# One of the weight sums of a Strassen-form feed-forward: a subtraction on VectorE in place of an accumulating transfer

## What was changed

The third sum s3 is no longer accumulated by a transfer. VectorE computes it as the second sum minus the block that is loaded for "q". s1 is w10 + w11, s2 is s1 + w00, and so s2 - w11 is w00 + w10, which is s3. The host stores four blocks for each group and not five, since w00 is no longer needed in the slot of "b"; the accumulating transfer of s1 reads the fourth block. The load of the slot of "b" is half as long. The fourth sum s4 overwrites s2 in place, and so it now waits for s3; in VectorE's order both sums stand behind the low half of "q", where s4 alone stood before it.

```diff
         for e in range(2):
             q = place[f, G, e]
             slot_free(sp, q)
-            sp.dma_start(stage[:, q % NSTAGE, 0:2 * n], w[:, 2 * n * e:2 * n * (e + 1)]).then_inc(loaded[q % NSTAGE], 16)
+            sp.dma_start(stage[:, q % NSTAGE, 0:(2 - e) * n], w[:, 2 * n * e:n * (e + 2)]).then_inc(loaded[q % NSTAGE], 16)
...
-        sp.dma_start(a22_buf[G % 2][:, 0:n], w[:, 4 * n:5 * n]).then_inc(st_a22[G % 2], 16)
+        sp.dma_start(a22_buf[G % 2][:, 0:n], w[:, 3 * n:4 * n]).then_inc(st_a22[G % 2], 16)
...
-    pool.dma_start(stage[:, q % NSTAGE, n:2 * n], group_source(f, G)[:, 4 * n:5 * n],
+    pool.dma_start(stage[:, q % NSTAGE, n:2 * n], group_source(f, G)[:, 3 * n:4 * n],
                    accum_op=ALU.add).then_inc(st_s1_in[G % 2], 16)
-def sum_s3(f, G):
-    n, q = group_kp(G) * P, place[f, G, 1]
-    pool.wait_ge(loaded[q % NSTAGE], 16 * (q // NSTAGE + 1))
-    pool.dma_start(stage[:, q % NSTAGE, n:2 * n], group_source(f, G)[:, n:2 * n],
-                   accum_op=ALU.add).then_inc(st_s3_in[G % 2], 16)
...
-            act.wait_ge((st_s1_in if name == "a" else st_s3_in)[G % 2],
-                        16 * (before(f, NG // 2) + G // 2 + 1))
+            if name == "a":
+                act.wait_ge(st_s1_in[G % 2], 16 * (before(f, NG // 2) + G // 2 + 1))
+            else:
+                act.wait_ge(st_s3, before(f, NG) + G + 1)
...
+    def sum_s3(G):
+        n, q = group_kp(G) * P, place[f, G, 1]
+        dve.wait_ge(st_a22[G % 2], 16 * (before(f, NG // 2) + G // 2 + 1))
+        dve.wait_ge(st_s2, before(f, NG) + G + 1)
+        dve.tensor_tensor(stage[:, q % NSTAGE, n:2 * n], s2_buf[G % 2][:, 0:n], a22_buf[G % 2][:, 0:n],
+                          ALU.subtract).then_inc(st_s3, 1)
     def sum_s4(G):
         n, q = group_kp(G) * P, place[f, G, 1]
         dve.wait_ge(loaded[q % NSTAGE], 16 * (q // NSTAGE + 1))
         dve.wait_ge(st_lo, split_of(f, "s2", G))
+        dve.wait_ge(st_s3, before(f, NG) + G + 1)
...
     part_lo("s2", 0)
+    sum_s3(0)
     sum_s4(0)
...
         if G + 1 < NG:
             part_lo("s2", G + 1)
-            sum_s4(G + 1)
...
         if G < NG:
             part_lo("q", G)
+        if G + 1 < NG:
+            sum_s3(G + 1)
+            sum_s4(G + 1)
...
-    return np.concatenate([block[0, 0], block[1, 0], block[0, 1], block[0, 0], block[1, 1]], axis=1)
+    return np.concatenate([block[0, 0], block[1, 0], block[0, 1], block[1, 1]], axis=1)
```

More of the change, by code:

```diff
@@ L384, in build @@
         st_s1_in = [sem("st_s1_in0"), sem("st_s1_in1")]
-        st_s3_in = [sem("st_s3_in0"), sem("st_s3_in1")]
+        st_s3 = sem("st_s3")
         st_s4 = sem("st_s4")
@@ L871, in sum_s1 @@
                 pool.wait_ge(loaded[q % NSTAGE], 16 * (q // NSTAGE + 1))
-                pool.dma_start(stage[:, q % NSTAGE, n:2 * n], group_source(f, G)[:, 4 * n:5 * n],
+                pool.dma_start(stage[:, q % NSTAGE, n:2 * n], group_source(f, G)[:, 3 * n:4 * n],
                                accum_op=ALU.add).then_inc(st_s1_in[G % 2], 16)
-            def sum_s3(f, G):
-                n, q = group_kp(G) * P, place[f, G, 1]
-                pool.wait_ge(loaded[q % NSTAGE], 16 * (q // NSTAGE + 1))
-                pool.dma_start(stage[:, q % NSTAGE, n:2 * n], group_source(f, G)[:, n:2 * n],
-                               accum_op=ALU.add).then_inc(st_s3_in[G % 2], 16)
             def ffn(f, n_norm):
                 sum_s1(f, 0)
-                sum_s3(f, 0)
                 sum_s1(f, 1)
-                sum_s3(f, 1)
                 for G in range(NG):
@@ L890, in ffn @@
                         sum_s1(f, G + 2)
-                        sum_s3(f, G + 2)
                 for k in range(KD):
```

## The computation

```python
D_MODEL, D_FF, SEQ = 1024, 2816, 512

def swiglu(h, w_gu, w_down):
    g, u = jnp.split(h @ w_gu, 2, axis=-1)
    return (jax.nn.silu(g) * u) @ w_down
...
        h = modulate(rms_norm(x, norm_g[i, 2]), sh2, sc2)
        x = x + 0.5 * g2 * swiglu(h, ffn_w_gu[i, 1], ffn_w_down[i, 1])
```

## Baseline

| | |
|---|---|
| median of 3 runs | 2807.55 us (2794.46 to 2811.48) |
| profiled execution | 2811.35 us, span 2809.7 us |
| TensorE (PE) busy | 2717.4 us, 97% |
| VectorE (DVE) busy | 1961.8 us, 70% |
| ScalarE (ACT) busy | 1236.9 us, 44% |
| GpSimd (POOL) busy | 403.0 us, 14% |
| bytes moved | 382.82 MB, 136 GB/s on average |
| chain that ended last | PE 83%, DVE 9%, ACT 3%, issue 3% |

### Profiler output for the unedited kernel

How to read it: one execution, slowest core, us unless ns; L and a number is a source line. 1 busy time by engine, 2 the same in 40 slices (tenths; PEclk the granted TensorE clock), 3 DMA queues, 4 the chain that set the end, 5 groups by cost and what they waited for, 6 DMA issues and landing times.

```text
span 2809.7 us, 49345 instructions
## 1 busy us (share of the span) xinstructions
PE 2717.4 (97%) x19483; PEld 2337.9 (83%) x19483; DVE 1961.8 (70%) x3036; ACT 1236.9 (44%) x2061; POOL 403.0 (14%) x504
## 2 busy tenths in 40 slices
PE   8999888999999999999999999999999999999998
PEld 7855777887888878888889999899998866799997
DVE  4587553666777555555359888798897876498886
ACT  3355443333333233222255455564554265464553
POOL 1000110112000111011121111211112300211111
PEclk8899999999999999999999999999999999999999
DMA  6331000674222555556437777477674310277673
GB/s 239 113 99 63 6 3 10 216 234 135 96 98 92 178 165 180 187 198 192 130 92 180 184 170 182 122 180 186 174 179 116 110 33 29 72 185 181 170 182 91
DMA packets 133114, 382.82 MB, mean 136 GB/s; under 512 B 16432, under 2 KB 26416, under 8 KB 132784
## 3 DMA queue, kind: packets, MB, share of 16 engines
q1 hardware_dynamic: 82480, 256.22, 27.8%
q0 software_dynamic: 50432, 123.76, 20.2%
HBM read 376.77 MB, written 2.10 MB: 135 GB/s over the span
## 4 chain that ended last, share of the span: by engine, by line
PE 83%; DVE 9%; ACT 3%; issue 3%; POOL 1%; DMA 1%; SPq 0%; POOLq 0%; DVEq 0%; ACTq 0%
PE psum L2594 12%; PE psum L2596 12%; PE psum L2595 12%; PE psum L2755 9%; PE psum L2757 9%; PE psum L2756 9%; DVE w_lo L1712 2%; PE psum L2882 1%; PE psum L2884 1%; PE psum L2883 1%; PE psum L3385 1%; PE psum L3396 1%; POOL rexp L803 1%; DVE hid_lo L1819 1%; PE psum L2857 1%
## 5 line engine op out<-in xcount | busy, mean ns | idle before, releaser
L1569 DVE TENSOR_TENSOR w_lo<-stage,w_hi 128x1024 fp32r<-128x1024 f32 (+2 forms) x261 | 297.7, 1141 | 326.5 <-ACT w_hi L935 326.4
L935 ACT ACTIVATE w_hi<-stage 128x1024 fp32r<-128x1024 f32 (+2 forms) x261 | 258.5, 991 | 508.0 <-PE psum L2596 460.4
L2594 PE MATMUL psum<-h_hi,w_hi 128*128 128x512 f32 (+1 forms) x1064 | 417.7, 393 | 3.5 <-DVE w_lo L1569 2.6
L2595 PE MATMUL psum<-h_lo,w_hi 128*128 128x512 f32 (+1 forms) x1064 | 416.1, 391 | 0.0
L2596 PE MATMUL psum<-h_hi,w_lo 128*128 128x512 f32 (+1 forms) x1064 | 416.0, 391 | 0.0
L2755 PE MATMUL psum<-h_hi,w_hi 128*128 128x256 f32 x960 | 270.1, 281 | 7.1 <-DVE w_lo L1712 7.1
L2757 PE MATMUL psum<-h_hi,w_lo 128*128 128x256 f32 x960 | 268.7, 280 | 0.0
L2756 PE MATMUL psum<-h_lo,w_hi 128*128 128x256 f32 x960 | 268.3, 280 | 0.0
L1048 ACT ACTIVATE w_hi<-stage 128x1024 fp32r<-128x1024 f32 (+1 forms) x192 | 192.9, 1005 | 149.0 <-PE psum L2757 124.5
L2755 PE MATMUL psum<-hid_hi,w_hi 128*128 128x256 f32 x840 | 238.3, 284 | 11.2 <-issue 10.7
L1712 DVE TENSOR_TENSOR w_lo<-stage,w_hi 128x1024 fp32r<-128x1024 f32 (+1 forms) x192 | 221.5, 1154 | 34.2 <-ACT w_hi L1048 32.7
(11 more groups left out here) (521 smaller groups left out, 6345.9 us busy)
## 6 DMA issues: line engine op xcount, KB each, us to landing
stage<-in_up SPq DMA_DIRECT2D x208, 512.0 KB, 4.1
mod_w<-in_mod_w POOLq DMA_DIRECT2D x144, 512.0 KB, 4.0
stage<-in_up POOLq DMA_DIRECT2D x120, 256.0 KB, 4.3
stage<-in_down SPq DMA_DIRECT2D x40, 512.0 KB, 4.2
stage<-in_down SPq DMA_DIRECT2D x48, 384.0 KB, 3.5
mod_w<-in_up SPq DMA_DIRECT2D x60, 256.0 KB, 3.9
stage<-in_down SPq DMA_DIRECT2D x32, 448.0 KB, 3.4
stage<-in_w_in SPq DMA_DIRECT2D x24, 512.0 KB, 3.4
```

The source lines that it names most:

```text
L935: act.activation(w_hi[:, c % 2, 0:kt * cols], stage[:, at % NSTAGE, 0:kt * cols], ACT.Copy).then_inc(hi_done, 1)
L1569: dve.tensor_tensor(w_lo[:, c % 2, 0:kt * cols], stage[:, place[c] % NSTAGE, 0:kt * cols], w_hi[:, c % 2, 0:kt * cols].bitcast(F32), ALU.s ...
L2594: pe.matmul(dst, wh[:, n], a_hi[:, k], start=start and n == 0, stop=False)
L2595: pe.matmul(dst, wh[:, n], a_lo[:, k], start=False, stop=False)
```

## A guess before measuring

The prediction took TensorE to set the pace, VectorE closest behind: 6 us for 60 up groups plus 2 us for stage starts less 2 us at down-round openings, +6 us, so 2814 us, 8 times in 10 between 2799 and 2836 us.

## Timing with the edit

The edit cost 1.4% of the run time.

The kernel became slower: 2845.7 us median (2833.66 to 2848.53, 4 runs) against 2808.89 us before (4 runs), a ratio of 1.0143 with a 95% interval of 1.0105 to 1.0182, about 37 to 40 us. The forecast was 2814 us, with a range that ended at 2836 us. Single executions of one kernel fall into two groups some 14 us apart, and in the traces that difference lies ahead of the first changed stage (its second sum starts at about 1459 or 1474 us), so the lengths of the changed stages compare more finely in the traces than the medians do.

A forecast was written before the change was run, and what follows sets the result against it.

The forecast's parts named there:

- Much of its idle time of about 0.6 us a group is waiting for ScalarE's rounded copies, and a VectorE that runs later finds these ready.: Up groups: VectorE's waits for ScalarE would give way, so 9.44 us of VectorE work just fits a 9.55 us group.
- about 9.55 us: Feed-forward stages of the second block: the time a steady up group takes TensorE, which was said to set the pace.
- busy time of 8.75 us: Up groups before the change: VectorE's busy time, about 8.75 us of a 9.55 us group.
- The size of the operation: One subtraction on VectorE takes 0.69 us, like the existing 128x512 sums; 96 groups make about 62 us of new work.
- The down groups: Down groups: VectorE busy 8.38 us of 10; no added time was forecast within these groups.
- credited the transfers with nothing: Removed accumulating transfers, their GpSimd issues and the doubled block's bytes did not set the time, so no gain from them.
- The alternative that the prediction named: Up groups: waits for ScalarE stay in full, each group grows about 0.5 us, near 2840 us; slower by over 1%: 0.18.
- The starts of the stages: Three stage starts: about 0.7 us added at each, 2 us in all.
- A gain of 2 us: Openings of down rounds: the moved fourth sum lets the first hidden-tile rounding remainder go up to 0.7 us earlier, perhaps 2 us back.

## Afterwards

### Why the prediction was wrong

- **The main cause.** One VectorE operation of 0.68 us was added to each group, and in the 60 up groups VectorE had almost no room for it. A pair here is a gate group and the up group behind it. VectorE's shortest loop over a pair was 19.37 us before, TensorE's is 168 matmuls x 0.117 us = 19.66 us: 0.29 us of room. Two subtractions lengthen the loop by 1.44 us, to 20.81 us, and VectorE sets the pace from there on. That is 1.15 us above TensorE's 19.66 us, or 34.5 us over 30 pairs; the 60 up groups took 627.4 us for 591.9 us. With the subtraction alone left out of the changed kernel they took 591.0 us, and with nothing but one more operation of that size put into the kernel before they took 625.0 us and the kernel 2839.86 us (ratio 1.0164).
- **The step that failed: "Much of its idle time of about 0.6 us a group is waiting for ScalarE's rounded copies, and a VectorE that runs later finds these ready."** It doesn't. The wait is 1.22 us in a steady pair before the change and 1.22 us after it, 24 times in each trace (three of them 1.11 us), since ScalarE rounds the second sum only behind the silu of a row that VectorE itself has just summed: the wait starts when VectorE arrives. With two roundings put ahead of the silu in the changed kernel the pair took 19.65 us and the kernel 2800.1 us, a ratio to before of 1.0021 (0.9995 to 1.0048). With only one rounding put ahead, the wait moved to the next operation, was still 0.90 us, and the pair gave back 0.5 us.
- **The length of a group, "about 9.55 us", was mis-sized, but this did not make the miss.** It was read from 88 matmuls in a stretch of 10 us. A stretch also counts the matmuls that are under way at its ends, and each record is 0.28 us long while one starts every 0.117 us. By starts a group is 9.83 us. The error made VectorE's room look smaller, not larger. VectorE is busy for 17.70 us of a pair of 19.37 us, 8.85 us a group; with 0.69 us more that is 9.54 us, which would have fitted into 9.83 us if the wait had given way. What belonged beside the group's length was VectorE's loop of 9.69 us, with the wait in it, and not its busy time of 8.75 us. The Trainium skill, Perfetto Trace Analysis, section "Tensor Engine Instruction (MATMUL, LD_WEIGHTS)", says of TensorE's records that their ends are estimated from the instruction's size and not observed. Here the records overlap more than twofold, so counts by starts are the ones to use.
- **The size of the operation was right.** The prediction had 0.69 us; the pair grew by 2 x 0.72 us. With the subtraction and the fourth sum put back where the fourth sum had stood, the pair took 20.64 us, so 0.17 us of the 1.44 us is the new place. In one of the two turns the low half of "q" now stands right behind that of the second sum and starts 0.80 us behind it (1883.15 to 1883.95 us in the trace after), as ScalarE's rounding of "q" ends only at 1883.91 us; with both roundings ahead of the silu it is 0.60 us. Before the change the fourth sum stood between the two.
- **The down groups came out as forecast, in part by luck.** They got no longer (263.7 for 266.0 us), where VectorE had been busy for 8.38 of 10 us and is busy for 9.07 now. But with the subtraction left out they took 256.9 us, so it cost about 7 us there too, and something as large came back. The prediction credited the transfers with nothing. In the kernel before they are the likely source of 7.6 us of VectorE's waits for staged blocks, which are gone after the change. With the subtraction left out the kernel's ratio was 0.9978 (0.9951 to 1.0004), which can't tell this from nothing.
- **The alternative that the prediction named came true.** It said that with ScalarE's waits left in full an up group would grow by about 0.5 us and the time would be near 2840 us. The up groups grew by 0.59 us (35.5 / 60). It was given too small a chance: none of the rows that the prediction went by told what ScalarE did before it ended the wait.
- **The starts of the stages and the round openings.** The first turn of each stage grew by 0.6 us (9.2 to 9.8 us), as the 0.7 us of the prediction. A gain of 2 us was forecast where a round of up groups gives way to down groups. It did not show: the turn of VectorE before the first down group took 11.8 us for 11.2 us.

### What to carry to other kernels

The room on the second-busiest engine is the pacing engine's period less the shortest loop that the second engine can run, with every wait that depends on its own earlier work left in, and not the idle share of a window. To find those waits, look at what the releasing engine did just before: if it was itself idle until the waiting engine's last result, the wait moves along and absorbs nothing. Where two such engines alternate, put the work that doesn't need the last result ahead of the work that does, on the releasing engine, before anything is added to the other.

### What the runs showed of the hardware

Two VectorE operations of 128x512 f32, of which the second waits for nothing of the first, start 0.60 to 0.61 us apart though the record of each lasts 0.68 us (1895.65 to 1896.26 us in the trace after). One that waits for the operation right in front of it starts 0.82 us behind it (1884.55 to 1885.37 us), or 0.72 us in the kernel before with one operation added (1870.21 to 1870.93 us of its trace). So waiting for the neighbour costs 0.1 to 0.2 us here. The Trainium skill, VectorE: DVE Perf Modes, "The DRAIN you can't avoid", says that the next operation does not start until the pipe is empty, that one that is not held starts earlier, and that a semaphore after each of a chain of copies costs nothing extra. Here each of these operations signals, and the 0.60 us comes with a signal and no wait on it. That agrees with the last two points; the cost seen here is that of the wait.

TensorE's matmuls of 256 columns started every 0.117 us in steady up groups, at a granted clock of 1.00, whether VectorE was 92% busy, as in the kernel before, or 96%, as with the subtraction and both roundings first.
